# A decoder layer in three parts instead of two, with a share of the expert rows summed by VectorE

## The edit

The x tiles are split 1, 2, 1 over three parts instead of 2, 2. The beats become a table for each part, 14 + 144 + 130 = 288 slots in all. In project, delta_rule, attention and out_project every second pair of a phase's slots (`by_dve`) is summed by VectorE straight into the residual rows h1 (`sum_rows`), two beats after their dots; those slots get no diagonal and no product. For a tile that lies wholly inside these 288 slots the accumulator starts empty instead of being seeded with h1, and `finish_tile` adds it to h1. A part with one x tile has no choose phase of its own; the scores tile and the beats are sized by the part's tiles.

```diff
@@ -48,7 +48,7 @@
 NT = len(SIZE)
 
 
-PARTS = [[0, 1, 2], [3, 4]]
+PARTS = [[0, 1], [2, 3], [4]]
 WCOLS = 256
 
 
...
@@ -157,6 +157,15 @@
 
         self.total, self.granted, self.over = total, 0, {1: [0], 2: [0, 0]}
 
+        self.summed, self.due, self.sums = whole.sem("summed"), [0, 0], 0
+        self.by_dve = []
+        for n in SHARE:
+            for k in ("project", "delta_rule", "attention", "out_project"):
+                self.by_dve += [m // PAIR % 2 == 1 for m in range(n[k])]
+            self.by_dve += [False] * (n["score_and_choose"] + n.get("choose", 0))
+        self.dve_upto = [sum(self.by_dve[:i]) for i in range(total + 1)]
+        self.pe_upto = [i - n for i, n in enumerate(self.dve_upto)]
+
     def _next(self, engine, n):
         a = self.at[engine]
         self.at[engine] = a + n
...
@@ -185,14 +194,42 @@
             row = bass.IndirectOffsetOnAxis(ap=self.idx[:, i:i + 1].bitcast(U32), axis=0)
             if i >= RING:
 
-                pool.wait_ge(self.combined, i - RING + 1)
+                self.consumed(pool, i - RING)
             pool.indirect_dma_start(self.ring[:, k, :], None, self.uv, row).then_inc(self.full[k], 16)
 
-    def dve(self, dve, n):
-        for i in self._next("dve", n):
+    def consumed(self, eng, i):
+
+        if self.by_dve[i]:
+            eng.wait_ge(self.summed, self.dve_upto[i + 1])
+        else:
+            eng.wait_ge(self.combined, self.pe_upto[i + 1])
+
+    def sum_rows(self, dve, n):
+
+        for i in range(self.sums, self.sums + n):
             k, tt = i % RING, i // SLOTS
             if i and i % SLOTS == 0:
                 self.finish_tile(dve, tt - 1)
+            if not self.by_dve[i]:
+                continue
+            dve.wait_ge(self.scaled, i + 1)
+            if self.dve_upto[i]:
+                dve.wait_ge(self.summed, self.dve_upto[i])
+            dve.scalar_tensor_tensor(out=self.h1[:, tt, :], in0=self.ring[:, k, D:2 * D],
+                                     scalar=self.weights[:, i % SMALL:i % SMALL + 1], in1=self.h1[:, tt, :],
+                                     op0=ALU.mult, op1=ALU.add).then_inc(self.summed, 1)
+        self.sums += n
+
+    def sum_rest(self, dve):
+
+        self.sum_rows(dve, sum(self.due))
+        self.due = [0, 0]
+
+    def dve(self, dve, n):
+        self.due.append(n)
+        self.sum_rows(dve, self.due.pop(0))
+        for i in self._next("dve", n):
+            k, tt = i % RING, i // SLOTS
             dve.wait_ge(self.full[k], 16 * (i // RING + 1))
             if i >= SMALL:
 
...
@@ -203,38 +240,51 @@
 
     def finish_tile(self, dve, tt):
 
-        dve.wait_ge(self.combined, SLOTS * (tt + 1))
-        dve.tensor_copy(self.h1[:, tt, :], self.acc[:]).then_inc(self.rows_out, 1)
+        end = SLOTS * (tt + 1)
+        dve.wait_ge(self.combined, self.pe_upto[end])
+        if self.dve_upto[end]:
+            dve.wait_ge(self.summed, self.dve_upto[end])
+        dve.tensor_tensor(self.h1[:, tt, :], self.h1[:, tt, :], self.acc[:], ALU.add).then_inc(self.rows_out, 1)
 
     def act(self, act, n):
         assert n % PAIR == 0
         for i in self._next("act", n)[::PAIR]:
-            b, bd = i % SMALL, i % DRING
+            b, m0 = i % SMALL, self.pe_upto[i]
             act.wait_ge(self.dotted, i + PAIR)
-            if i >= DRING:
-
-                act.wait_ge(self.combined, i - DRING + PAIR)
+            if i >= SMALL and self.by_dve[i - SMALL]:
+                act.wait_ge(self.summed, self.dve_upto[i - SMALL + PAIR])
+            if not self.by_dve[i] and m0 >= DRING:
+
+                act.wait_ge(self.combined, m0 - DRING + PAIR)
             act.activation(self.acts[:, b:b + PAIR], self.dots[:, b:b + PAIR], ACT.Gelu).then_inc(self.gelued, 1)
             act.wait_ge(self.gelued, i // PAIR + 1)
             for m in range(PAIR):
                 act.activation(self.weights[:, b + m:b + m + 1], self.acts[:, b + m:b + m + 1], ACT.Copy,
                                scale=self.gates[:, i + m:i + m + 1]).then_inc(self.scaled, 1)
+            if self.by_dve[i]:
+                continue
             act.wait_ge(self.scaled, i + PAIR)
             for m in range(PAIR):
-                act.activation(self.diag[:, bd + m, :], self.ident[:], ACT.Copy,
+                act.activation(self.diag[:, m0 % DRING + m, :], self.ident[:], ACT.Copy,
                                scale=self.weights[:, b + m:b + m + 1]).then_inc(self.diag_s, 1)
 
     def pe(self, pe, n):
         for i in self._next("pe", n):
-            k, tt = i % RING, i // SLOTS
-            if i % SLOTS == 0:
-                self.seed(pe, tt)
+            k, tt, m = i % RING, i // SLOTS, self.pe_upto[i]
+            if self.by_dve[i]:
+                continue
+            inside, opens = (tt + 1) * SLOTS <= self.total, m == self.pe_upto[tt * SLOTS]
+            if opens:
+                if not inside:
+                    self.seed(pe, tt)
+                elif tt:
+                    pe.wait_ge(self.rows_out, tt)
             pe.wait_ge(self.full[k], 16 * (i // RING + 1))
-            pe.wait_ge(self.diag_s, i + 1)
+            pe.wait_ge(self.diag_s, m + 1)
             for a in range(2):
-                mm = pe.matmul(self.acc[:, a * 512:(a + 1) * 512], self.diag[:, i % DRING, :],
-                               self.ring[:, k, D + a * 512:D + (a + 1) * 512], start=False, stop=False,
-                               skip_group_check=True)
+                mm = pe.matmul(self.acc[:, a * 512:(a + 1) * 512], self.diag[:, m % DRING, :],
+                               self.ring[:, k, D + a * 512:D + (a + 1) * 512],
+                               start=inside and opens, stop=False, skip_group_check=True)
             mm.then_inc(self.combined, 1)
 
     def seed(self, pe, tt):
...
@@ -250,8 +300,9 @@
     return bass.AP(tensor=ap.tensor, offset=ap.offset, ap=[[0, n]] + [list(x) for x in ap.ap])
 
 
-SHARE = {"project": 34, "delta_rule": 60, "attention": 44, "out_project": 16, "score_and_choose": 40,
-         "score_own": 14, "choose": 32}
+SHARE = [{"project": 0, "delta_rule": 0, "attention": 0, "out_project": 0, "score_and_choose": 14},
+         {"project": 22, "delta_rule": 36, "attention": 26, "out_project": 8, "score_and_choose": 20, "choose": 32},
+         {"project": 30, "delta_rule": 36, "attention": 20, "out_project": 8, "score_and_choose": 36}]
 
 
 def project(nc, dram, cst, keep, W, mix, part, beats):
...
@@ -1468,13 +1520,15 @@
                 choice.sub_keys(dve, o)
             choice.rows(dve, 1)
             mix.dve(dve, beats.get(HP + 3, 0))
+            if N == 1 and not own:
+                mix.sum_rest(dve)
 
 
 def choose(nc, cst, scores, idx, gates, mix, tt, beats):
 
     with ExitStack() as ctx:
         t = Tools(nc, ctx)
-        choice = Choice(t, cst, scores, idx, gates, tt)
+        choice = Choice(t, cst, scores[:, 1, :, :], idx, gates, tt)
         upto = lambda a, b: sum(beats.get(k, 0) for k in range(a, b))
         block = ctx.enter_context(nc.Block())
 
...
@@ -1665,13 +1720,13 @@
         with ExitStack() as front:
             f = Tools(nc, front)
             W = Weights(f, dram)
-            mix = Mixing(nc, t, f, dram, cst, y, h1, idx, gates, acc, out, sum(SHARE.values()) + SHARE["choose"])
+            mix = Mixing(nc, t, f, dram, cst, y, h1, idx, gates, acc, out, sum(sum(x.values()) for x in SHARE))
             state = {"hist": f.sb("hist", [P, QC, CONV - 1]), "cw": f.sb("conv_cols", [P, QC * CONV]),
                      "S": f.sb("S", [P, 4, DK]), "kT": f.sb("kT", [QKD, H, T]), "V": f.sb("V", [P, NT, H, 64]), "y": y, "h1": h1}
             shared = mix.ring[:].rearrange("p k d -> p (k d)")
             for part in range(len(PARTS)):
                 NJ = len(PARTS[part])
-                n = SHARE if part else dict.fromkeys(SHARE, 0)
+                n = SHARE[part]
                 with ExitStack() as tokens:
                     m = Tools(nc, tokens)
                     TP = sum(SIZE[j] for j in PARTS[part])
...
@@ -1683,22 +1738,25 @@
                                       shared[:, at:end].rearrange("p (a b) -> p a b", a=QC))
                         with ExitStack() as blocks:
                             W.place(nc, blocks)
-                            project(nc, dram, cst, keep, W, mix, part, spread(list(range(QC + 8)), n["project"]))
+                            project(nc, dram, cst, keep, W, mix, part, spread(list(range(QC + 4 * NJ)), n["project"]))
                         steps = [("n", c) for c in range(8)] if part else []
                         for jj in range(NJ):
                             steps += [("f", jj), ("g", jj), ("a", jj)] + [("l", jj, l) for l in range(1, LEVELS)] + [(k, jj) for k in "wvo"]
                         delta_rule(nc, dram, cst, keep, mix, part, spread(steps, n["delta_rule"]))
-                    steps = [(k, jj) for jj in range(NJ) for k in "prt"] + [("u", i) for i in range(2 * H)]
```

(27 more changed lines are left out.)

## The program it belongs to

```python
h = h + jnp.concatenate([y_gdn, y_mla], axis=-1) @ w_out[l]
h = h + peer(rms_norm(h, ffn_norm[l]), w_pq[l], sub_keys[l], expert_u[l], expert_v[l])
# in peer: 16 best of 256 sums of key scores per head give experts and gates
h = jnp.einsum('ped,pd->pe', expert_u[eb], xb)
return jnp.einsum('pe,ped->pd', jax.nn.gelu(h, approximate=False) * gb, expert_v[eb])
```

## Where the time went without the edit

| what | value |
|---|---|
| median of three runs | 2171.02 us |
| the profiled execution | 2170.6 us, span 2168.8 us |
| TensorE (PE) busy | 1738.6 us, 80% |
| VectorE (DVE) busy | 1218.0 us, 56% |
| ScalarE (ACT) busy | 602.4 us, 28% |
| GpSimd (POOL) busy | 626.5 us, 29% |
| gathers of expert rows | 536.90 MB, 62.5% of the 16 DMA engines' span |

### Profiler output for the unedited kernel

The page is one execution under the profiler, slowest core; times in us unless marked ns, Lnnn a source line. Parts: engine busy times, 40 slices in busy tenths (PEclk is TensorE's granted clock), DMA queues, the critical chain, the costliest instruction groups (busy, mean ns, idle before and its releaser), DMA issues. The chain is left out here.

```text
span 2168.8 us, 20713 instructions
## 1 busy us (share of the span) xinstructions
PE 1738.6 (80%) x6523; PEld 1050.0 (48%) x6523; DVE 1218.0 (56%) x2816; ACT 602.4 (28%) x1608; POOL 626.5 (29%) x531
## 2 busy tenths in 40 slices
PE   7868847897577998998689899967578777787786
PEld 6658725775225654766346566622233333333332
DVE  4246653138995545776475344899555554555554
ACT  3112232122234624242358423322211111111111
POOL 0000000003242323222144223334355545555451
PEclk9959975798788999999899999988799999999999
DMA  4200000237787978675589789978699999999997
GB/s 164 74 1 1 1 30 0 107 129 286 302 347 308 361 288 324 224 267 194 185 324 343 306 337 346 330 304 359 250 420 421 421 421 421 421 421 421 421 421 299
DMA packets 88206, 596.25 MB, mean 275 GB/s; under 512 B 11268, under 2 KB 14468, under 8 KB 16952
## 3 DMA queue, kind: packets, MB, share of 16 engines
q0 software_dynamic: 73728, 536.90, 62.5%
q1 hardware_dynamic: 13240, 57.46, 7.3%
q10 hardware_dynamic: 1152, 0.81, 0.1%
HBM read 593.04 MB, written 2.10 MB: 274 GB/s over the span
## 5 line engine op out<-in xcount | busy, mean ns | idle before, releaser
L189 POOL DMA_INDIRECT ring<-in_expert_uv,idx x272 | 324.6, 1194 | 1204.5 <-PE acc L235 587.8
L235 PE MATMUL acc<-ring,diag 128*128 128x512 f32 x1088 | 533.0, 637 | 101.0 <-ACT diag L224 81.2
L1606 PE MATMUL acc<-big_ring,big_diag 128*128 128x512 f32 x960 | 462.4, 639 | 150.9 <-ACT big_diag L1593 150.9
L1570 DVE CUSTOM_DVE_ANT_0 big_ring<-big_ring,y 128x1024 f32<-128x1024 f32 x240 | 293.8, 1225 | 277.5 <-DMA big_ring<-in_expert_uv,stage 277.5
L1606 PEld LDWEIGHTS acc<-big_ring,big_diag 128*128 128x128 f32 x960 | 190.4, 204 | 422.8 <-issue 223.5
L235 PEld LDWEIGHTS acc<-ring,diag 128*128 128x128 f32 x1088 | 212.9, 204 | 352.1 <-issue 349.4
L1551 POOL DMA_INDIRECT big_ring<-in_expert_uv,stage x240 | 297.0, 1237 | 276.1 <-PE acc L1606 229.7
L200 DVE CUSTOM_DVE_ANT_0 ring<-ring,y 128x1024 f32<-128x1024 f32 x272 | 322.0, 1222 | 52.2 <-DMA ring<-in_expert_uv,idx 50.3
L1589 ACT ACTIVATE big_acts<-big_dots 128x4 f32<-128x4 f32 x60 | 12.3, 205 | 500.5 <-DVE big_dots L1570 500.5
L1406 PE MATMUL key_banks<-xnT,w_blocks 128*128 128x256 f32 x512 | 119.3, 388 | 1.6 <-DVE xnT L1450 1.6
L217 ACT ACTIVATE acts<-dots 128x2 f32<-128x2 f32 x136 | 27.4, 201 | 305.3 <-DVE dots L200 197.4
(11 more groups left out here) (283 smaller groups left out, 1902.3 us busy)
## 6 DMA issues: line engine op xcount, KB each, us to landing
w_blocks<-in_w_in SPq DMA_DIRECT2D x18, 1024.0 KB, 6.7
w_blocks<-in_w_pq SPq DMA_DIRECT2D x16, 1024.0 KB, 4.9
w_blocks<-in_w_out SPq DMA_DIRECT2D x8, 1024.0 KB, 7.9
ring<-in_expert_uv,idx POOLq DMA_INDIRECT x272, 7.9
big_ring<-in_expert_uv,stage POOLq DMA_INDIRECT x240, 27.5
h<-in_x SPq DMA_DIRECT2D x4, 512.0 KB, 6.4
keysT<-in_keysT SPq DMA_DIRECT2D x2, 1024.0 KB, 4.8
out<-h SPq DMA_DIRECT2D x4, 512.0 KB, 3.1
```

The lines of the kernel that those rows point to most:

```text
L189: pool.indirect_dma_start(self.ring[:, k, :], None, self.uv, row).then_inc(self.full[k], 16)
L235: mm = pe.matmul(self.acc[:, a * 512:(a + 1) * 512], self.diag[:, i % DRING, :], self.ring[:, k, D + a * 512:D + (a + 1) * 512], start=Fal ...
L1570: dve.tensor_tensor_reduce(out=ring[:, k, 0:D], in0=ring[:, k, 0:D], in1=xn[:, tt, :], scale=1.0, scalar=0.0, op0=ALU.mult, op1=ALU.add, a ...
L1606: mm = pe.matmul(acc[:, n * 512:(n + 1) * 512], diag[:, k, :], ring[:, k, D + n * 512:D + (n + 1) * 512], start=False, stop=False, skip_gr ...
```

## Forecast, written ahead of the run

It took the tail as bound by gathers and the stretch before as bound by no single engine, mostly TensorE. 95 us gained less 45 for the third part gives 50; 2171 - 41 - 50 = 2080 us, range 2010 to 2135.

## Measured

The edit cost 4.8% of the run time.

The changed kernel took 2278.67 us (median of four runs, 2269.7 to 2280.96) against 2171.56 us for the kernel before, a ratio of 1.0485 (95% interval 1.0464 to 1.0506): 107 us slower. The profiled execution has a span of 2277.5 us.

A forecast was written before the change was run, and what follows sets the result against it.

The forecast's parts named there:

- 41 us off the tail: Gathers after the phases: 16 fewer slots there at 2.54 us each save 41 us.
- 95 us off the phases through the sums handed to VectorE: Phases beside gathers: 145 us less TensorE work against 131 us more on VectorE, taken as a 95 us gain.
- 45 us on for the third part: Phases: rereading weights, half-width products and one more set of norms, loads and joins at the borders cost 45 us.
- The 20 us for narrow products: TensorE in the third part: products at half width cost little more than half of wide ones, about 20 us.
- the 20 to 40 us for the borders: Phase borders: one more set of norms, loads and joins for the third part, 20 to 40 us.
- net of slots per engine: Slots beside phases: 74 fewer on TensorE, 145 us; VectorE gets 90 sums, 110 us, and 16 dots, 21 us.
- From all-serial, 145 - 131 = 14 us, to all hidden, 145, I take 95: Delta rule and attention: gain between 14 us, VectorE's added work all exposed, and 145 us, all hidden; 95 taken.
- strongest way to the other side: Sums lengthen the delta rule's VectorE chain and held ring rows starve gathers: 2190 us; chance of slower 0.07.
- two slow phases more: Last term of the slower case, in the phases, given no size of its own; that case totals 2190 us.
- Gathers were foretold to begin near 340 us: First part: with one x tile fewer, gathers begin near 340 us; before, the first 500 us held none.
- A sum was put at 1.22 us: VectorE: each of 90 sums takes about 1.22 us, estimated from other passes over 128x1024, 110 us together.
- 16 dots of 1.22 us: VectorE beside the phases: 16 dots more, put at 21 us.

## Afterwards

### Why the prediction was wrong

It foretold 2080 us, and the changed kernel took 2278.7. It took three terms: 41 us off the tail, 95 us off the phases through the sums handed to VectorE, 45 us on for the third part. The first was nearly right, the second wrong by about 100 us, and the third by 66. That leaves some 30 us, which are the slots themselves: 16 more of them stand in the phases, and each costs the phases more in three parts than in two.

**The main cause is the third part.** With three parts and not one slot on VectorE the kernel took 2275.0 us, 101.8 us more than before, of the change's 107. The step that failed is the price of the third part, which the prediction put at "about 20 us of TensorE, plus 20 to 40 us for one more set of norms, loads and joins". The mechanism was the right one and its size was not: with almost no slots inside the phases, three parts took 111.2 us longer than two (one execution each), 14 to 27 us in each of the five kinds of phase. The 20 us for narrow products held: those products took 21 us more. What failed is the 20 to 40 us for the borders, which measured 90: 74 us of TensorE idling, 26 of them for blocks of weights that one tile no longer covers, and 16 us by which TensorE's other products took longer. The idling stands in every kind of phase, 9 to 20 us in each, where the prediction counted one set of borders for the whole part.

**The slots don't fill these gaps.** With 288 slots inside, and all of them on TensorE, the phases took 1710.2 us where the kernel before takes 1555.5, 155 us more: TensorE's busy time before the tail by 47 us (1274 to 1321), its idle time by 107 (281 to 389). 111 us are the price without slots. Half of the rest is that 16 more slots stand there: before, 256 slots lengthened the bare phases of 1210 us by 346, 1.35 us each, so 16 are about 22 us by this estimate; the last 22 us are that all 272 cost 1.43 us each in the new layout. The tail gave back 40 us in that kernel. So moving 16 slots from the tail, at 2.56 us each, to the phases at 1.35 was worth about 19 us by itself, and only that was to be set against the new part; the prediction counted the tail's 41 us whole and had the other side only inside its net of slots per engine (74 fewer on TensorE, 16 dots more on VectorE). (This profiled execution, 2285 us, is the slowest of its six runs, so its phases may be some microseconds long.)

**The sums on VectorE gained nothing.** 95 us had been put on them. In two parts, with 76 slots so summed and the parts and the slots left where they were, the kernel took 2178.0 us against 2173.2; in three parts, 2278.7 with the sums against 2275.0 without. The failed step is "From all-serial, 145 - 131 = 14 us, to all hidden, 145, I take 95". It took the removed TensorE work at its full price and hid 81 of the 131 us of added VectorE work. Leaving the 90 slots' sums out on both engines (2226.0 us) shows the prices: 176 us of products on TensorE, with their diagonals on ScalarE, cost 49 us, and 115 us of sums on VectorE cost 53. So the phases are a chain through TensorE, VectorE and ScalarE, and either engine's slot work hides in its own gaps for more than half, and stands in the chain for the rest. That the chain is shared was said in the prediction, but two thirds of the full gain (95 of 145) were kept all the same.

**The clock took part of the exchange back.** That step was missing. In the two-part kernel the 76 slots are 76 x 1.96 = 149 us of products, and TensorE's busy time fell by 94 us only. In the attention the granted clock fell from 0.94 to 0.78 once half the slots' products were gone, the slots' passes left took 779 ns for 608, and the attention's own products 67.6 us for 55.4. What this cost in time is read from these rows alone; no run held the clock. The Trainium skill, page "TensorE: Matmul & The Clock Gate", section "What's actually happening", has TensorE's clock at either 1.2 or 2.4 GHz by how busy the engine has lately been. The trace agrees: with 44, 22 and no slots in the same attention the mean granted clock was 0.94, 0.78 and 0.57, and the slots' 512-column passes in the changed kernel took 592 ns in the median and 1222 at most.

**What held.** Gathers were foretold to begin near 340 us and began at 331. The tail was foretold 41 us shorter and was 36 shorter. A sum was put at 1.22 us and took 1.28. The "strongest way to the other side" blamed VectorE's sums and the ring; with every slot summed by TensorE the loss stayed, so it was not that way. Nor do its terms add up: 2171 - 41 + 131 - 20 + 45 is 2286 us before the "two slow phases more", and it stated 2190. That 2286 lies near the 2278.7 measured is luck. Two small readings were off as well: 16 dots of 1.22 us are 20 us and not 21, and the third part read 26.5 MB more and not 22 (57.46 to 84.01 MB on the queue of the weights).

### What to carry to other kernels

Before a layer is cut into more parts, measure the phases without the filler work, and multiply: here one more part cost 14 to 27 us in each of its five kinds of phase, and work spread between the steps didn't fill it. An earlier start of background work is worth only what that work costs at its old place less what it costs at the new one. Handing work from a busy engine to a less busy one pays only by the share of it that lies on the chain, on both sides; leaving the work out for one run prices each side directly.

### What the runs showed of the hardware

- Filler products were cheap where TensorE idled, as the granted clock rose with them. In two parts the attention of the second part took 147 us bare at a granted clock of 0.57, and 164 us at 0.94 with 44 slots in it: 84 us of products cost 17 us there. The attention's own products took 106.2 us bare and 55.4 us with the slots among them. This is also a part of why work taken away from TensorE returned so little.
- A three-operand VectorE sum of 128x1024 in float32, both tensors in SBUF, took 1282 ns, against 1222 ns for two-tensor passes of that size.
- In the kernel after, the 22 blocks of weights (1 MB each, but for one of 704 KB in each part) issued before the gathers began landed after 4.6 to 9.4 us, 4.9 in the median, and the 44 issued beside the gathers after 4.6 to 25.4 us, 9.0 in the median. With two buffers TensorE waited 8.0 us for blocks in the kernel before and 47.5 us in the kernel after (23.2 + 20.5 + 3.8), 40.6 of them in the two parts with one x tile: 14.0 in the first, without gathers for most of it, and 26.6 in the last, beside them.
